# Five casts and the first chunks of a hybrid block: another order of casts, chunks, saves and PSUM banks

## The diff under test

- The first conv piece is now cast second, after `ADA` 0 and ahead of `ADA` 1 to 3. The same slots of the ring take the same pieces.
- On TensorE, `K` (0, 0) follows `ADA` 0; `K` (1, 0) and (0, 1) follow `ADA` 1; `K` (1, 1) and (0, 2) follow `ADA` 2; `K` (1, 2), (0, 3) and (1, 3) follow `ADA` 3. Before, three chunks came between `ADA` 2 and `ADA` 3, and five after `ADA` 3.
- PSUM banks with an open group (of `ADA` or of the chunks) are skipped when the next group is given a bank.
- The save of the first conv piece comes after the save of the recurrent piece ("R", 0, 2), not first.
- One load of `x` of tile 1 is issued ahead of the constants.

```diff
@@ ORDERS (the strings of ACT, DVE and SP, their starts only)
-        "xxxx234xhhxxxhhcgcgcgcgvrsvrwscwgcgtievrfsvwrscwtiegfqctigefvrsvrwscwtiegfqctigefvrsvrwscwtiegfqctigefvrsvrwscwtiegfqcti"
+        "xxxxx2hh34xxxhhcgcgcgcgvrsvrwscwgcgtievrfsvwrscwtiegfqctigefvrsvrwscwtiegfqctigefvrsvrwscwtiegfqctigefvrsvrwscwtiegfqcti"
...
-        "10xnxnx4nxn25hxnhxnxndxfndfhffhdffdffpgpugbubpgubpgubvsvsccpgubpgubivscvspciugbmmzpozugboivsvcscpiugbmmzpozugboivsvsccpi"
+        "10xnxnxnxn4xhn2h5xnxndxfnhfhdffdffdffpgpugbubpgubpgubvsvsccpgubpgubivscvspciugbmmzpozugboivsvcscpiugbmmzpozugboivsvsccpi"
...
-        "xxxxc1111sssssxsssrsssrsrsssxxrrsssksxxxbgxtrxrrxxooxsxxororsrrrxxxrroxrrrrtrrrrrxxroorxorrrrrrrrrrxxrrxtrxrxroxroxroxro"
+        "xxxx1c111sssssxsssrsssrsrsssxxrrsssksxxxbgxtrxrrxxooxsxxororsrrrxxxrroxrrrrtrrrrrxxroorxorrrrrrrrrrxxrrxtrxrxroxroxroxro"
@@ program()
-    p += [("T", 0, 0), ("T", 0, 1), ("T", 0, 2), ("T", 0, 3), ("ADA", 0, 0), ("ADA", 0, 1), ("T", 1, 0), ("T", 1, 1), 
-          ("T", 1, 2), ("T", 1, 3), ("ADA", 0, 2), ("K", 0, 0), ("K", 0, 1), ("K", 1, 0), ("ADA", 0, 3), ("K", 1, 1), 
-          ("K", 0, 2), ("K", 1, 2), ("K", 0, 3), ("K", 1, 3)]
+    p += [("T", 0, 0), ("T", 0, 1), ("T", 0, 2), ("T", 0, 3), ("ADA", 0, 0), ("K", 0, 0), ("T", 1, 0), ("T", 1, 1), 
+          ("T", 1, 2), ("T", 1, 3), ("ADA", 0, 1), ("K", 1, 0), ("K", 0, 1), ("ADA", 0, 2), ("K", 1, 1), ("K", 0, 2), 
+          ("ADA", 0, 3), ("K", 1, 2), ("K", 0, 3), ("K", 1, 3)]
@@ place_groups()
-            if 0 < seen.get("ada", 0) and self.adas < 4 and nb % NBK == self.bank[("ada", 0)]:
+            while nb % NBK in held:
                 nb += 1
...
                 if j == 0:
                     group(it, "ada", 26)
+                    held.add(self.bank[("ada", 0)])
...
+                    if j == 3:
+                        held.remove(self.bank[("ada", 0)])
...
                 if j == 0:
                     for kind in kinds:
                         group(it, kind, 0)
+                        held.add(self.bank[(kind, i)])
                 t += 2 * len(kinds) * MM
                 if j == 3:
                     for kind in kinds:
                         self.time[(kind, i)] = t
+                        held.remove(self.bank[(kind, i)])
@@ list_words()
-        for key in self.first_use:
-            if is_saved(key):
-                put("SP", "s", key)
+        saved = [key for key in self.first_use if is_saved(key)]
+        saved.insert(saved.index(('R', 0, 2)) + 1, saved.pop(0))
+        for key in saved:
+            put("SP", "s", key)
```

More of the change, by code:

```diff
@@ L309, in place_groups @@
         self.tev = {}
-        self.adas = 0
+        held = set()
         ta = td = tp = 0
@@ L318, in place_groups @@
             if k == "ADA":
-                self.adas = j + 1
                 if j == 0:
                     group(it, "ada", 26)
+                    held.add(self.bank[("ada", 0)])
                 else:
```

## What the kernel has to compute

```python
mod = silu(c) @ w_ada + b_ada                      # per sequence, 3 x 1024
shift, scale, gate = split(mod)
h = rmsnorm(x, g_norm) * (1 + scale) + shift
z = h @ w_in                                       # 8704 columns
sc_b, sc_c, sc_v, sc_g, rg_v, rg_g, m_a, m_b = split(z)
y_a = (sc_b * causal_conv3(sc_c * sc_v) * silu(sc_g)) @ sc_w_out
y_b = (rg_lru(causal_conv4(rg_v)) * silu(rg_g)) @ rg_w_out
merged = sigmoid(m_a + b0) * y_a + sigmoid(m_b + b1) * y_b
out = rmsnorm(x + gate * (merged @ w_out), g_final)
```

## Where the time went without the edit

| | |
|---|---|
| median of 3 runs | 1449.41 us (1448.34 to 1451.65) |
| the profiled execution | 1449.32 us; span of its slowest core, core 1, 1447.7 us |
| spans of the 8 cores | 1435.2 to 1447.7 us |
| TensorE busy | 1389.9 us, 96% of the span |
| VectorE, ScalarE, GpSimd busy | 70%, 60%, 27% |
| busy share of the DMA engines, 0 to 15, 15 to 30, 30 to 45, 45 to 60 us | 0.85, 1.02, 1.02, 1.03 |
| the same, 60 to 75, 75 to 90, 90 to 110, 110 to 150, 150 to 200, 200 to 300 us | 1.03, 1.01, 1.02, 1.00, 1.00, 0.94 |
| TensorE busy of those stretches up to 60 us | 0.00, 4.19, 5.22, 13.75 us |
| chain that ended last, by engine | TensorE 85%, DMA 8%, VectorE 3%, issue 2% |

### Its profile

One profiled execution on the slowest core, in us unless ns is written; L12 is line 12 of the kernel. 1 busy time (PEld: TensorE's weight loads), 2 busy tenths in 40 slices (PEclk: granted clock), 3 DMA queues, 4 the chain that ended last, 5 costly groups with the idle time before them and its releaser, 6 DMA issues.

```text
span 1447.7 us, 23623 instructions; the slowest of 8 cores (1435.2 to 1447.7 us)
## 1 busy us (share of the span) xinstructions
PE 1389.9 (96%) x6544; PEld 631.5 (44%) x6544; DVE 1012.4 (70%) x1490; ACT 862.8 (60%) x1285; POOL 386.3 (27%) x617
## 2 busy tenths in 40 slices
PE   1899999999999998999999999999999999999996
PEld 1444444444444443444444444444444444444443
DVE  3468998753589887786687756877578775777514
ACT  3147678763467867853688437874488626873211
POOL 3234443323344642311123111221022211221013
PEclk7899999999999999999999999999999999999999
DMA  9999999897956446576347653476445764435521
GB/s 207 186 203 222 224 208 200 185 222 192 225 191 192 160 146 215 174 221 191 127 147 211 211 186 131 160 185 217 156 144 177 215 196 151 152 117 189 186 76 73
DMA packets 71160, 259.59 MB, mean 179 GB/s; under 512 B 30068, under 2 KB 30196, under 8 KB 51192
## 3 DMA queue, kind: packets, MB, share of 16 engines
q1 hardware_dynamic: 62072, 223.61, 48.4%
q0 software_dynamic: 8960, 34.47, 15.9%
HBM read 246.91 MB, written 39.33 MB: 198 GB/s over the span
## 4 chain that ended last, share of the span: by engine, by line
PE 85%; DMA 8%; DVE 3%; issue 2%; POOL 1%; ACT 0%; DVEq 0%; POOLq 0%; SPq 0%; ACTq 0%
PE bank L788 58%; PE bank L881 9%; PE bank L895 7%; PE bank L875 7%; DMA ring_s<-wada 3%; PE bank L861 2%; PE bank L852 2%; DMA ring_s<-wsc 2%; DMA wsc<-ring_s 1%; DVE vbuf_s L1220 1%; DMA ring_s<-wm 1%; DMA out<-ring_s 1%; PE bank L823 1%; DVE gx_s L1275 0%; POOL ubuf_s L1502 0%
## 5 line engine op out<-in xcount | busy, mean ns | idle before, releaser
L788 PE MATMUL bank<-hT_s,ring_s 128*128 128x512 bf16 x4048 | 897.5, 380 | 6.3 <-DMA ring_s<-wsc 5.3
L788 PEld LDWEIGHTS bank<-hT_s,ring_s 128*128 128x128 bf16 x4048 | 396.6, 98 | 488.4 <-issue 17.1
L1220 DVE SCALAR_TENSOR_TENSOR vbuf_s<-rbuf_s,cst_s,vbuf_s 128x512 f32<-128x512 f32 x240 | 191.2, 797 | 86.5 <-ACT rbuf_s L988 68.3
L881 PE MATMUL bank<-prg_s,ring_s 128*128 128x512 bf16 x610 | 141.6, 379 | 0.0
L1458 POOL TENSOR_TENSOR merged_s<-ubuf_s,gbuf_s 128x512 bf16<-128x512 f32 x56 | 82.4, 1471 | 183.4 <-DVE gbuf_s L1304 168.1
L965 ACT ACTIVATE pbuf_s<-bank 128x512 f32<-128x512 f32 x64 | 38.1, 595 | 153.5 <-PE bank L788 128.3
L1002 ACT ACTIVATE vbuf_s<-bank,cst_s 128x512 f32<-128x512 f32 x80 | 62.2, 777 | 81.9 <-PE bank L788 78.3
L1275 DVE TENSOR_TENSOR_SCAN gx_s<-gx_s,hst_s 128x512 f32<-128x512 f32 x80 | 104.3, 1313 | 0.2
L875 PE MATMUL bank<-pa_s,ring_s 128*128 128x512 bf16 x432 | 102.0, 379 | 0.0
L895 PE MATMUL bank<-wout_s,merged_s 128*128 128x512 bf16 x448 | 100.6, 379 | 0.0
L1078 ACT ACTIVATE ubuf_s<-bank,prm_s 128x512 f32<-128x512 f32 x64 | 44.1, 689 | 80.4 <-PE bank L788 80.3
(11 more groups left out here) (158 smaller groups left out, 1765.1 us busy)
## 6 DMA issues: line engine op xcount, KB each, us to landing
ring_s<-wsc SPq DMA_DIRECT2D x83, 1024.0 KB, 6.0
ring_s<-wsc SPq DMA_DIRECT2D x50, 1088.0 KB, 6.3
xb_s<-x SPq DMA_DIRECT2D x59, 512.0 KB, 5.4
out<-vbuf_s SPq DMA_DIRECT2D x22, 512.0 KB, 6.9
ring_s<-wm POOLq DMA_DIRECT2D x8, 1088.0 KB, 14.1
ring_s<-wall POOLq DMA_DIRECT2D x8, 1024.0 KB, 40.8
wsc<-ring_s SPq DMA_DIRECT2D x8, 1024.0 KB, 15.7
wsc<-ring_s SPq DMA_DIRECT2D x6, 1088.0 KB, 11.8
```

The lines of the kernel that those rows point to most:

```text
L788: ins = e.matmul(bk[:, :], lhsT=ws[:, o:o + 128], rhs=hT[i % 2][:, kc, :], start=(kc == 0), stop=(kc == 7))
L881: ins = e.matmul(bk[:, :], lhsT=ws[:, o:o + 128], rhs=prg[:, i % 2, kc, :], start=(kc == 0), stop=(kc == NRC - 1))
L1220: e.scalar_tensor_tensor(out=v_, in0=rb_[:, t:t + TT], scalar=cst[:, C_RGW + 4 * j + t:C_RGW + 4 * j + t + 1], in1=v_, op0=ALU.mult, op1=A ...
```

## Timing with the edit

Run time stayed within half a per cent, up by 0.29%.

The changed kernel took 1455.25 us (median of 10 runs) and the kernel before 1450.13 us (10 runs); the ratio of the undisturbed runs is 1.0029, 95% interval 1.0018 to 1.0040. That is 4.2 us slower (0.0029 x 1450). Timed again beside the kernel before at a later time, the ratio was 1.0026 (1.0016 to 1.0036). In some executions one die of the chip ran at a lower clock than the other; those are left out of every ratio, and where they were all of that kind, in one group of three experiments, only the four cores of the other die are compared.

What follows compares the result with a forecast made beforehand. DMA engines were taken to set the pace up to 60 us and stay full to 150 us. The sum 3.1 - 1.1 - 1.0 = 1.0 us faster gave 1448.3 us, 8 times in 10 between 1444.5 and 1452.0 us.

Steps and rivals of the forecast that it cites:

- takes its traffic out of the way at 62 us but puts it back before 128 us, so I give it half: First conv piece's save, behind three recurrent pieces: might land the 128 us piece earlier; half credit, leaving 1.0 us lost.
- The way to the other side: Late save or lost queue place lands the 128 us piece 3 us later, ending about 1452.5 us; slower by over 0.2%: 0.13.
- should land at the same time: Start: the fifth of five cast pieces still lands at 52.45 us, with 20 chunk matmuls behind it instead of 34.
- 14 matmuls, 3.1 us, move into gaps: Start: 14 chunk matmuls of 0.22 us each move into gaps where TensorE waits for DMA, 3.1 us earlier.
- The bank that has only just been finished, 0.5 us: First group of tile 1 after the chunks takes a just finished bank; costs perhaps 0.5 us.
- Up to 1.5 us for the clock: Last 20 chunk matmuls: costs up to 1.5 us if the clock is at 0.50 when they begin.
- A TensorE that comes earlier waits for DMA instead, and the gain does not reach the end: At 128.31 us TensorE, 2 us earlier, waits for a cast piece for most of these 2 us, unless it lands earlier.
- The wait for a merge piece at 299.78 us may take some more: TensorE's wait for a merge piece at 299.78 us may take more of the gain; no size given.

## Looking back

### Why the prediction was wrong

The forecast was 1448.3 us (1444.5 to 1452.0), a gain of 1 us. Measured were 1455.25 us against 1450.13 us, ratio 1.0029.

**The main cause is the place of the first conv piece's save** (its bf16 copy to DRAM for later tiles). The change issues it at 124.73 us (core 7) in place of 62.47 us, when the DMA engines are full, ahead of the save of the fourth recurrent piece. That save then takes 22.3 to 27.7 us from issue to landing in place of 14.7 to 17.4 us. A cast into its slot is issued at 162 to 165 us in place of 154 to 156 us, GpSimd stands still for it, VectorE waits for GpSimd's `ubuf` (an intermediate of the conv branch, 4.42 us on core 7), and TensorE waits up to 5.8 us near 187 us at the gates' matmuls (up to 1.4 us before). On core 7 the granted clock then read 0.50 until 190 us, and 32 matmuls behind the wait took 8.64 us in place of 7.07 us. With this late save alone in the kernel before the ratio was 1.0021, where the whole change had 1.0026 on the same chip: 3.0 of 3.8 us. With the save moved still further back, behind the saves of all other conv and recurrent pieces, the fourth recurrent piece's save took 11.3 to 13.7 us and the kernel was 2.0 us faster than before (0.9986). The duration of the fourth recurrent piece's save follows the place of the moved one in every profile: 14.2 to 18.7 us in the four with the moved save in its old place, 20.2 to 30.0 us in the six with it late. Whether it waits behind the other save in SyncE's queue or shares the full DMA engines with it, no run separates.

- **The save "takes its traffic out of the way at 62 us but puts it back before 128 us, so I give it half."** This step failed. The traffic was taken for the only effect, and the casts before 128 us for its only victims. Those casts were in fact helped: in none of the six profiles with the late save does TensorE wait for DMA between 60 and 150 us. But SyncE issues its saves in a fixed order and casts wait on saves, so what mattered was the save behind it and the cast of 155 us. In the kernel before six of eight cores already wait 0.5 to 2.5 us there for that save, so there is little or no slack. The way to the other side that was named did have the late save in it, with a price of 3 us, close to the 3.0 us measured; but it led through the piece of 128 us, and that wait disappeared from all cores of the changed kernel. The agreement of the two numbers is luck.
- **The fifth cast piece "should land at the same time" and sets the start.** This failed too. The load of `x` ahead of the two constants was described, but has no term in the sum. The constants then came at 20.6 and 25.4 us, the last load of `x` at 40.2 us (35.9 to 40.2 us over the cores, 30.6 to 36.8 us before), and the start waited for it and no longer for casts. The second conv piece started at a median of 65.6 us in place of 62.5 us, where 2 us earlier than before had been forecast. Its price is small and not settled. In the kernel before, the load of `x` ahead of the constants cost 1.4 +- 0.6 us a core by itself, without a later second conv piece; the whole change is 0.7 us above the late save alone, which is within the intervals; and the changed kernel with only the save put back still started late (median 65.1 us) and took the time of the kernel before (0.9996, 0.9982 to 1.0009).
- **14 matmuls, 3.1 us, move into gaps.** The count was right, the worth was not. With the save and the constants both put back, the second conv piece started at a median of 61.9 us, 0.6 us earlier than before, at best 2.5 us on one and the same core (59.86 us against 62.32 us on core 1), and the kernel took the same time as before (0.9999, 0.9990 to 1.0008). In each later round a chunk had to wait 0.50 us for VectorE behind its `ADA` piece (the `w_ada` piece that gives its scale and shift), which was not in the sum.
- **The bank that has only just been finished, 0.5 us.** The first group of tile 1 behind the chunks did wait, 0.88 us in place of 0.5 us, for ScalarE's `pbuf` copy, which reads such a bank.
- **Up to 1.5 us for the clock.** It did not come at that place: the last 14 chunk matmuls took 3.18 us, 227 ns each, against 221 ns in the kernel before. It came behind the later waits instead: 1.6 us near 188 us as told above, and, with the save and the constants put back, 2.7 us at 107 us (16 matmuls in 6.27 us in place of 3.61 us, at a granted clock of 0.50). The sum had no term for that.
- **A TensorE that comes earlier waits for DMA instead, and the gain does not reach the end.** This was right, though mostly at another place. With the save and the constants put back, the waits of core 7 were at 97 and 107 us (0.89 and 3.60 us); the wait at 128 us was left on three cores, at 0.6 to 1.0 us.
- **The wait for a merge piece at 299.78 us may take some more.** It was 2.25 us in the slowest core, against 0.83 us. It was 2.27 us on core 7 with the save and the constants put back as well, where the kernel was not slower, so it does not explain the loss.

One run does not fit well: the changed kernel with the constants put back, which still has the late save and its waits of 4.5 to 6.7 us on four cores, had a ratio of 1.0001 (0.9988 to 1.0014). Its interval and that of the late save alone (1.0012 to 1.0031) barely overlap. The traces offer a reading that was not tested. With the save put back as well, six cores waited 0.4 to 3.6 us for a cast piece at 106 to 109 us; with the late save, none did. So the late save may have won there about what it lost near 187 us. The changed kernel was not timed beside it, so how large its loss is on that chip stays open. The 3.0 us of the late save were measured twice, but on one chip.

### What to carry to other kernels

Here casts, saves and reloads shared full DMA engines, and the price of a moved save was paid by the cast that waited for the save behind it. Before moving a store that nobody waits for, look up which of its new followers somebody does wait for, and how much slack that wait has. Here it had next to none at 155 us and enough at 192 us: the same store cost 3.0 us in one place, and moved to the other it gained 2.0 us. GpSimd, which issues the casts in the same stream as its arithmetic, stopped that arithmetic for 7.12 us with the cast. Price a long wait of TensorE with the slower clock behind it, too. And an item that the diff changes but the sum has no term for (here one letter in SyncE's order) deserves a look at what was in flight at that time.

### What the runs showed of the hardware

- With the casts filling the DMA engines, a tiny load took its turn like a large one. On SyncE's queue of core 7 landed, one after the other, 512 KB of `x` (16.5 us), constants of 84 KB (20.6 us) and 8 KB (25.4 us), and three times 512 KB (30.0, 35.3 and 40.2 us): 4.1 to 5.3 us each, whatever the size. All have 128 rows. The Trainium skill, "DMA: Bandwidth & Descriptors", section "Queues, rings and completion order", says that each DMA engine takes turns between the queues it has work for, a packet at a time. The landings agree with it, but no run here separates the turns from other reasons.
- The first eight chunk matmuls after 14.78 us of idle time took 3.57 us, 446 ns each, against 236 ns (1.89 us for 8) a few microseconds later. The granted clock of that core (the column behind GpSimd's) read 1.00 over both stretches, so it didn't show the slow start; on core 6 of the same execution it read 0.50 from 38 to 46 us:

```profile
30.00:45.00 15.00, 2.50 (x6) 0.90 (x7) 4.16 (x15) 3.45 (x6) 2.81 (x4) 1.00 1.01 190
45.00:60.00 15.00, 14.00 (x165) 8.72 (x163) 6.93 (x28) 2.05 (x2) 3.60 (x5) 1.00 1.03 164
```
- A wait of TensorE was paid again in clock. Behind 5.08 us of waiting the granted clock read 0.50 and 32 matmuls took 8.64 us; behind 3.60 us it read 0.50 and 16 took 6.27 us. Behind waits of 1.40 and 0.47 us 32 matmuls took 7.07 us and 16 took 3.61 us.
